# Norm factor through a scratch row, layer outputs on the sync engine, unit sums behind the eviction, a shorter head

## The chip, the cores and the metric

The kernel runs on one core of one Trainium2 chip. The metric is the device time of one execution in microseconds. PE is the matrix engine (PEld its weight loads), DVE the vector engine, ACT the scalar engine, POOL the GpSimd engine, SP the sync engine, which only issues transfers here.

## The reference

A two-layer decoder trunk over 1024 prompt tokens and 32 sample tokens (8 sequences of 4), width 1024, in float32:

```
z = rmsnorm(x, g_norm) @ w_in          # 3328 columns: q 512 | k 128 | v 128 | ga 512 | bg | cg | hc | gc (512 each)
q, k = rope(q), rope(k)
oa = attention(q, k, v)                # window 128, 8 heads on 2 kv heads, sinks; the sample uses a cache
yc = causal_conv(cg * hc)              # depthwise, 3 taps
mix = [oa * silu(ga), bg * yc * silu(gc)]
x = x + mix @ w_out
x = x + sigmoid(x @ w_pg) * (p @ w_pp)
```

After the layers a last norm gives y. Also returned per layer: the last keys and values, the last two conv inputs, and the updated sample caches.

## The kernel before

All activations stand with the model width on the partitions and the 1056 tokens along the free axis, in three chunks of 352 columns. Every big product is done in three passes: x and the weights are split into a high part (`act[..][:, 0]`, `ws[..][:, 0]`) and a low part, and PE runs high*high, high*low and low*high (L469). One *group* is one weight tile on one chunk: 8 x 3 = 24 matmuls of 352 columns into one of four PSUM banks of `ring`, about 3.8 us.

**Stages.** A layer has stage A (26 tiles of w_in, in the order k, q0 to q3, v, then four times cg, hc, gc, bg, then ga0 to ga3; with three chunks each 78 *slots*), stage B (8 tiles of w_out) and stage C (8 tiles of w_pg with w_pp). The engines' programs are written out by hand, slot by slot, and each engine runs its own in order; semaphores join them. SP loads weight tiles into two halves of `stage`; for w_in POOL scales them by g (L444), ACT makes the high part (`split_weights`, L782), POOL the low part (L450), and PE waits for it.

**The norm's factor.** It is not applied to x but to the results of stage A: DVE computes one factor per token in `nr[:, 5, :]` (128 tokens on the partitions, 9 blocks), and `rb` holds it on all partitions along the tokens. Before, DVE made diagonal matrices `diag` from it, and PE multiplied them by a matrix of ones after slot 6 of layer 0 and slot 2 of layer 1 (`broadcast`, L602, L605); ACT copied the result to `rb` (L884 to L887). DVE multiplies the rope tables by `rb` (L1262, L1263, slot 7), and v, cg, hc, gc, ga as it takes them out of their banks (L1247 to L1258).

**The head.** PE turns x block by block (L615), with idle transposes before (L622: 10, then 14). ACT writes the high part of a turned block (L815), DVE the low part (L1080); ACT also splits weight tile 0 after block 0 and tile 1 after block 6. Slot c of layer 0 waits for the low parts of blocks up to 3c+2.

**The units.** Attention of the prompt is cut in 16 units u (a block of 128 queries and one kv head), started in slots 26, 28, 30, 33, 35, 38, ... (`start_of`: 26 + 12u/5), each spread over ten slots around the groups of the second half of A. With s the start:

- slot s-3: ACT (L866 to L868) and DVE (L1206, L1209, `split_low`) write high and low halves of q and k
- slot s: PE scores (L483); ACT (L941) and DVE (`scores_of`, L1176 to L1182) take them and find the maximum
- s+1: ACT exponentials (L854); s+2: DVE sums them (L1156, L1158), ACT scales (L916, the norm)
- s+4: PE turns them (L492), ACT takes the high part (L937); s+5: DVE the low part (`probs_low`, L1217), POOL masks both (L423, L426)
- s+7: PE multiplies by v (`pv`, L507) inside the group, at its fifth tile; ACT shifts one half to the other partitions (`ot`, L932), and DVE adds the two (`take_o`, L1226). The next unit's pv waits for this sum (`o_taken`), since both use the bank pO.

On ACT the norm and the shift stand in the slot's order: exponentials, q and k halves, norm, SiLU of a gate, shift. On DVE the slot began with probs_low, the sums of exponentials and the eviction of the bank, then came split_low, the convolution (hc slots, L1305 to L1309) or a product (gc slots, L1329), and then

```
                    for u in at_slot(s, o=7):
                        if u not in last:
                            take_o(l, u)
                    for u in at_slot(s, scores=0):
                        scores_of(l, u)
```

The sums fall in slots 33 (hc), 35 (hc), 37 (gc), 40 (bg), 42 (cg), 45 (hc), 47, 49, 52, 54, 57, 59, 61, 64, 66 and 69: cycles of five units in twelve slots.

**Layer outputs.** After slot 70 PE turns the last keys and conv inputs, ACT copies them out of PSUM, and ACT issued 13 small transfers of them to the outputs (L964 to L973).

Of the kernel before, what the change touches and what calls it, by code (L numbers as in the profile page):

```python
# [34 lines left out]
def hybrid_trunk(nc, x_prompt, x_sample, cache_k, cache_v, state_conv, p_prompt, p_sample, g_norm, w_in,  # L35
# [40 lines left out]
    BCAST, KC_TURN, SC_TURN, QPACK, V_TURN = (6, 2), 9, 10, 17, 19  # L76
# [7 lines left out]
    R_TABLES, ROPES = 7, (8, 9, 11, 13, 16)  # L84
# [57 lines left out]
    NSQ = B_SLOTS - NCH  # L142
    NTAIL = 5 + 2 * DS
    CONSTS = 16 * (1 + DEPTH * 4)

    with ExitStack() as ctx:
# [123 lines left out]
        def y_stored(b):  # L270
# [8 lines left out]
            ss_done mean_done root_done r_done diag_done bcast_done rb_done  # L279
# [26 lines left out]
        def _(sp):  # L306
            for l in range(DEPTH):
                for f in range(FT):
# [7 lines left out]
                    if w >= 2:  # L316

                        sp.wait_ge(w_lo, w - 1)
                        sp.wait_ge(w_hi, w - 1)
                    if f < NA:  # L320
# [135 lines left out]
        def _(pe):  # L456
# [141 lines left out]
            def broadcast(l):  # L598

                pe.wait_ge(S["diag_done"], l + 1)  # L600
                for b in range(NB):
                    mm = nc.tensor.matmul(pS[:, b * P:(b + 1) * P], ones[:], diag[:, b, :], start=True, stop=True)  # L602
                    if b == 3:
                        mm.then_inc(S["bcast_done"], 1)
                mm = nc.tensor.matmul(pO[:, 0:P], ones[:], diag[:, NB, :], start=True, stop=True)  # L605
                mm.then_inc(S["bcast_done"], 1)
# [22 lines left out]
            idle_turns(aux[:, 3, 0:P], 14)  # L629
            for l in range(DEPTH):  # L630
# [3 lines left out]
                for f in range(NA):  # L634
                    w = l * FT + f
                    for c in range(NCH):
# [19 lines left out]
                        if s == BCAST[min(l, 1)]:  # L656
                            broadcast(l)
                        if s == KC_TURN:
                            pe.wait_ge(S["kc_in"], 16 * (l + 1))
                            pe.wait_ge(S["rb_done"], 3 * (l + 1))  # L660
                            for b in range(DB):
                                mm = nc.tensor.transpose(pS[:, b * P:(b + 1) * P], kside[:, b, :], ident[:])
                            mm.then_inc(S["kc_turned"], 1)
                        if s == SC_TURN:
                            pe.wait_ge(S["sc_in"], 16 * (l + 1))
                            for j in range(4):
# [102 lines left out]
        def _(sc):  # L769
# [41 lines left out]
            for b in range(NB + 1):  # L811
# [4 lines left out]
                if b == 0:  # L816
                    split_weights(0)
# [20 lines left out]
            for l in range(DEPTH):  # L838
# [3 lines left out]
                for s in range(A_SLOTS):  # L842
# [39 lines left out]
                    if s == BCAST[min(l, 1)]:  # L882
                        sc.wait_ge(S["bcast_done"], 2 * l + 1)
                        nc.scalar.activation(rb[:, 0:512], pS[:, 0:512], ACT.Copy).then_inc(S["rb_done"], 1)  # L884
                        sc.wait_ge(S["bcast_done"], 2 * l + 2)
                        nc.scalar.activation(rb[:, 512:SEQ], pS[:, 512:SEQ], ACT.Copy).then_inc(S["rb_done"], 1)
                        nc.scalar.activation(rb[:, SEQ:T], pO[:, P - NS:P], ACT.Copy).then_inc(S["rb_done"], 1)  # L887
# [67 lines left out]
                    if s == TAILS:  # L955
# [9 lines left out]
                        for r in range(2):  # L965
                            o = 2 + DS - 2 + r
                            sc.dma_start(new_conv_sample[l, :, r, :], ctail[o:o + DS * (DB - 1) + 1:DS, :]).then_inc(out, 16)
                        sc.dma_start(new_k_prompt[l, 0].rearrange("k g d -> k (g d)"), ptcp[:, 0, 0:P]).then_inc(out, 16)
                        sc.dma_start(new_v_prompt[l, 0].rearrange("k g d -> k (g d)"), vlast[:]).then_inc(out, 16)
                        for r in range(DS):  # L970
                            sc.dma_start(new_k_sample[l, :, WB - DS + r].rearrange("b g d -> b (g d)"),
                                         ptcp[r:r + DS * (DB - 1) + 1:DS, 0, P:2 * P]).then_inc(out, 16)
                            sc.dma_start(new_v_sample[l, :, WB - DS + r].rearrange("b g d -> b (g d)"),  # L973
                                         vsmp[r:r + DS * (DB - 1) + 1:DS, :]).then_inc(out, 16)
# [60 lines left out]
        def _(ve):  # L1035
# [13 lines left out]
            def norm_scale(n, bs=slice(0, NB + 1)):  # L1049
# [6 lines left out]
                if n < DEPTH:  # L1056
                    link(last)
# [17 lines left out]
            ve.wait_ge(const_made, 5)  # L1075
            for b in range(NB + 1):
# [32 lines left out]
            for l in range(DEPTH):  # L1109
# [6 lines left out]
                else:  # L1116
# [3 lines left out]
                V.tensor_tensor(diag[:], ident[:].rearrange("p (a n) -> p a n", a=1).to_broadcast([P, NB + 1, P]),  # L1120
                                     nr[:, 5, :].rearrange("p (b a) -> p b a", a=1).to_broadcast([P, NB + 1, P]),
                                     ALU.mult).then_inc(S["diag_done"], 1)
# [106 lines left out]
                for s in range(A_SLOTS):  # L1229
# [27 lines left out]
                    elif kind == "ga":  # L1257
                        V.tensor_tensor(gate[:, s % 2, :], src, r, ALU.mult).then_inc(fr, 1)  # L1258
                    if s == R_TABLES:
                        ve.wait_ge(S["rb_done"], 3 * (l + 1))  # L1260
# [183 lines left out]
```

## Time and profile before

| | |
|---|---|
| runs | 1155.02, 1155.00, 1154.49 us; median 1155.0 |
| profiled execution | 1154.99 us; its span, first to last instruction, 1153.1 us |
| PE busy | 1141.4 us (99%) |
| PE weight loads | 1126.5 us (98%) |
| DVE busy | 675.4 us (59%) |
| ACT busy | 500.9 us (43%) |
| POOL busy | 500.2 us (43%) |
| granted clock of PE over the span | 0.999 |

Busy shares are means over the whole span. Matmuls overlap, and their ends are modelled, so PE's share also covers short waits. An engine's row in a timeline shows in brackets how long the engine sat idle before it and what released it.

### The profile page before, as it was taken

How to read it: one execution, taken by the hardware profiler on the slowest of the kernel's cores; microseconds unless marked ns; L12 is line 12 of the kernel's file. 1: busy time of each engine (PE TensorE's matmuls, PEld its weight loads, DVE VectorE, ACT ScalarE, POOL GpSimd, SP SyncE). 2: the span in 40 equal slices, each digit the busy share in tenths (PEclk: the TensorE clock that was granted, in tenths of full speed). 3: DMA queues.
4: the chain of work that ended last, by engine and by line, in shares of the span. 5: the costliest groups of instructions: out<-in, count | busy, mean ns of one | idle time of the engine just before them, and what ended most of it. 6: DMA issues, size and time to landing. Idle time of an engine off the chain costs nothing.

```text
span 1153.1 us, 18898 instructions
## 1 busy us (share of the span) xinstructions
PE 1141.4 (99%) x7321; PEld 1126.5 (98%) x7321; DVE 675.4 (59%) x1230; ACT 500.9 (43%) x1129; POOL 500.2 (43%) x655
## 2 busy tenths in 40 slices
PE   8999999999999999999999999999999999999998
PEld 8999999999999999999999999999999999999997
DVE  3445868888845444455642476878785444444443
ACT  6322556666633221333322146575755322133334
POOL 4574446566643232222455434565656423222220
PEclk9999999999999999999999999999999999999999
DMA  8631111111111212111063311111111212211103
GB/s 241 173 94 55 37 38 37 38 38 37 38 43 56 73 39 69 47 46 42 19 185 85 82 38 38 37 38 37 38 38 38 67 50 57 65 47 46 47 1 151
DMA packets 125920, 70.44 MB, mean 61 GB/s; under 512 B 41108, under 2 KB 121828, under 8 KB 125800
## 3 DMA queue, kind: packets, MB, share of 16 engines
q1 hardware_dynamic: 122976, 63.43, 19.3%
q10 hardware_dynamic: 2856, 5.82, 2.1%
q8 instruction: 58, 0.95, 0.4%
q14 instruction: 30, 0.25, 0.1%
HBM read 59.10 MB, written 6.76 MB: 57 GB/s over the span
## 4 chain that ended last, share of the span: by engine, by line
PE 92%; DVE 6%; ACTq 1%; issue 1%; ACT 1%; POOL 0%; POOLq 0%
PE ring L469 82%; PE aux L507 2%; PE aux L483 2%; DVE yc L1309 2%; PE aux L492 1%; DVE up L1305 1%; PE aux L622 1%; DVE yc L1307 1%; DVE tmp L1252 1%; DVE raw L1226 0%; PE aux L563 0%; DVE kst L1209 0%; PE aux L595 0%; PE aux L556 0%; PE aux L725 0%
## 5 line engine op out<-in xcount | busy, mean ns | idle before, releaser
L469 PE MATMUL ring<-act,ws 128*128 128x352 f32 x6048 | 998.8, 322 | 1.1 <-POOL ws L450 1.1
L469 PEld LDWEIGHTS ring<-act,ws 128*128 128x128 f32 x6048 | 965.7, 188 | 4.8 <-POOL ws L450 1.4
L450 POOL TENSOR_TENSOR ws<-stage,ws 128x256 fp32r<-128x256 f32 x352 | 282.7, 835 | 513.5 <-ACT ws L782 513.5
L791 ACT ACTIVATE act<-tmp 128x352 fp32r<-128x352 f32 x120 | 59.7, 497 | 233.9 <-DVE tmp L1348 143.7
L444 POOL TENSOR_TENSOR stage<-stage,gT 128x256 f32<-128x256 f32 x208 | 143.5, 721 | 26.4 <-DMA stage<-in_w_in_dram 23.5
L782 ACT ACTIVATE ws<-stage 128x1024 fp32r<-128x1024 f32 (+1 forms) x84 | 91.6, 1090 | 42.4 <-PE ring L469 20.2
L1073 DVE TENSOR_TENSOR act<-tmp,act 128x352 fp32r<-128x352 f32 x120 | 71.8, 599 | 54.1 <-ACT act L791 53.4
L1371 DVE TENSOR_TENSOR tmp<-ring,gate 128x352 f32<-128x352 f32 x48 | 25.2, 524 | 85.6 <-ACT gate L1007 85.6
L423 POOL TENSOR_SCALAR_AFFINE_SELECT pw<-pw 128x512 fp32r<-128x512 f32 x56 | 39.3, 704 | 71.1 <-ACT pw L937 63.5
L1346 DVE TENSOR_TENSOR tmp<-ring,act 128x352 f32<-128x352 f32 x48 | 25.2, 525 | 66.8 <-PE ring L469 66.8
L469 PE MATMUL ring<-pT,ws 128*128 128x352 f32 x288 | 53.7, 322 | 0.0
L1007 ACT ACTIVATE gate<-ring 128x352 f32<-128x352 f32 x48 | 22.4, 466 | 63.5 <-PE ring L469 63.5
L469 PEld LDWEIGHTS ring<-pT,ws 128*128 128x128 f32 x288 | 47.2, 188 | 0.0
L921 ACT ACTIVATE gate<-gate 128x352 f32<-128x352 f32 x48 | 23.8, 496 | 51.2 <-DVE gate L1258 26.1
L854 ACT ACTIVATE comb<-comb,st 128x128 f32<-128x128 f32 x64 | 24.9, 391 | 45.7 <-DVE st L1182 45.7
L854 ACT ACTIVATE ptcp<-ptcp,st 128x128 f32<-128x128 f32 x64 | 25.0, 391 | 43.5 <-DVE st L1182 43.5
L426 POOL TENSOR_SCALAR_AFFINE_SELECT pw<-pw 128x1024 fp32r<-128x1024 f32 x28 | 36.0, 1285 | 1.9
L483 PE MATMUL aux<-kst,qst 128*128 128x256 f32 (+1 forms) x256 | 35.9, 283 | 0.0
L1309 DVE SCALAR_TENSOR_TENSOR yc<-up,cwT,yc 128x352 f32<-128x352 f32 (+1 forms) x48 | 34.6, 722 | 1.7
L881 ACT ACTIVATE raw<-ring 128x352 f32<-128x352 f32 x24 | 11.1, 464 | 54.3 <-PE ring L469 54.3
L1209 DVE TENSOR_TENSOR kst<-kT,kst 64x128 fp32r<-64x128 f32 x64 | 33.0, 516 | 2.0
L1270 DVE TENSOR_TENSOR rotq<-rotq,sinT 128x1056 f32<-128x1056 f32 x8 | 10.7, 1340 | 38.8 <-DMA rotq<-raw 38.8
(203 smaller groups left out, 1033.2 us busy)
## 6 DMA issues: line engine op xcount, KB each, us to landing
stage<-in_w_in_dram SPq DMA_DIRECT2D x36, 512.0 KB, 3.9
stage<-in_w_in_dram SPq DMA_DIRECT2D x32, 256.0 KB, 3.9
stage<-in_w_pg_dram SPq DMA_DIRECT2D x16, 512.0 KB, 3.8
rotq<-raw ACTq DMA_DIRECT2D x32, 132.0 KB, 2.5
xnat<-in_x_prompt_dram SPq DMA_DIRECT2D x8, 512.0 KB, 7.5
stage<-in_w_out_dram SPq DMA_DIRECT2D x32, 128.0 KB, 2.9
stage<-in_w_out_dram SPq DMA_DIRECT2D x16, 256.0 KB, 3.1
out_dram<-ynat SPq DMA_DIRECT2D x5, 512.0 KB, 2.7
```

The lines of the kernel that those rows point to most:

```text
L423: pool.affine_select(out=halves[:, 0, own], in_=halves[:, 1, own], fill=0.0, base=0, pattern=[[0, 4], [1, P]], **cur).then_inc(S["masked"], 1)
L426: pool.affine_select(out=halves[:, 1], in_=halves[:, 1], fill=0.0, base=0, pattern=[[0, 8], [-1, P]], **prev).then_inc(S["masked"], 1)
L444: scaled = nc.gpsimd.tensor_tensor(part, part, gT[:, l, k:k + 2].rearrange("p (k a) -> p k a", a=1) .to_broadcast([P, 2, P]), ALU.mult)
L450: rest = nc.gpsimd.tensor_tensor(ws[:, s, 1, k:k + 2, :], stage[:, s, k:k + 2, :], ws[:, s, 0, k:k + 2, :].bitcast(F32), ALU.subtract)
L469: mm = nc.tensor.matmul(out, ws[:, w % 2, wp, kw, :], x[:, xp, kx, cs], start=(i == 0 and wp == 0 and xp == 0), stop=(i == n - 1 and wp == 1))
L483: mm = nc.tensor.matmul(pS4[:, t, keys], qst[:, g, t, :], kst[:, g, part, keys], start=(part == 0), stop=(part == 1))
L782: nc.scalar.activation(ws[:, w % 2, 0, 0:n, :], stage[:, w % 2, 0:n, :], ACT.Copy).then_inc(w_hi, 1)
L791: nc.scalar.activation(dst, tmp[:, s % 2, :], ACT.Copy).then_inc(S["hi_out"], 1)
L854: nc.scalar.activation(cb[:, t, :], cb[:, t, :], ACT.Exp, bias=st[:, 1, t:t + 1], scale=SCALE, accum_out=st[:, 4, t:t + 1]).then_inc(S["ex ...
L1073: V.tensor_tensor(dst, tmp[:, s % 2, :], hi.bitcast(F32), ALU.subtract).then_inc(done, 1)
L1209: V.tensor_tensor(kst[half, gg, 1, key], kT[own, tok], kst[own, gg, 0, key].bitcast(F32), ALU.subtract).then_inc(S["qk_lo"], 1)
L1309: link(V.scalar_tensor_tensor(ytmp[:, c, 0:n], up[:, c * CH + i:c * CH + i + n], w3[i], ytmp[:, c, 0:n], ALU.mult, ALU.add))
```

## The change

1. Factor: `diag` and the 9 matmuls go. PE transposes `nr[:, 5, :]` once (`turn_r`), ACT copies the nine rows to `vlast`, writes them to a scratch row in DRAM by two transfers, waits for these, and issues one transfer that spreads the row over the 128 partitions of `rb`. The rope tables are scaled in slot 8 instead of 7, and the first ropes move by a slot.
2. The 13 output transfers of a layer are issued by SP, ahead of the load of w_out's second tile.
3. DVE's `take_o` stands right behind the eviction of the bank.
4. Head: 8 idle transposes instead of 14 in the second batch; DVE, not ACT, makes the high part of weight tile 0.

```
-    R_TABLES, ROPES = 7, (8, 9, 11, 13, 16)
+    R_TABLES, ROPES = 8, (9, 10, 11, 13, 16)
...
+                    if f == NA + 1:
+                        sp.wait_ge(S["tail_taken"], 3 * (l + 1))
...
+                        sp.dma_start(new_conv_prompt[l, 0], ctail[0:2, :]).then_inc(out, 16)
...
-            def broadcast(l):
-                pe.wait_ge(S["diag_done"], l + 1)
-                for b in range(NB):
-                    mm = nc.tensor.matmul(pS[:, b * P:(b + 1) * P], ones[:], diag[:, b, :], start=True, stop=True)
...
+            def turn_r(l):
+                pe.wait_ge(S["r_ready"], l + 1)
+                nc.tensor.transpose(pO[0:NB + 1, 0:P], nr[:, 5, :], ident[:]).then_inc(S["r_turned"], 1)
...
-            idle_turns(aux[:, 3, 0:P], 14)
+            idle_turns(aux[:, 3, 0:P], 8)
...
-                            pe.wait_ge(S["rb_done"], 3 * (l + 1))
...
-                if b == 0:
-                    split_weights(0)
...
+                        rows = vlast[0:NB + 1, :]
+                        sc.wait_ge(S["r_turned"], l + 1)
+                        if l:
+                            sc.wait_ge(S["tail_out"], 16 * NTAIL * l)
+                        nc.scalar.activation(rows, pO[0:NB + 1, 0:P], ACT.Copy).then_inc(S["r_rows"], 1)
+                        sc.wait_ge(S["r_rows"], l + 1)
+                        sc.dma_start(r_row[l, 0:SEQ].rearrange("(b p) -> b p", p=P), rows[0:NB, :]).then_inc(S["r_out"], 16)
+                        sc.dma_start(r_row[l:l + 1, SEQ:T], rows[NB:NB + 1, P - NS:P]).then_inc(S["r_out"], 16)
+                        sc.wait_ge(S["r_out"], 32 * (l + 1))
+                        sc.dma_start(rb[:], r_row[l:l + 1, :].to_broadcast([P, T])).then_inc(S["rb_done"], 16)
...
-                        sc.wait_ge(S["tail_taken"], 3 * (l + 1))
-                        out = S["tail_out"]
-                        sc.dma_start(new_conv_prompt[l, 0], ctail[0:2, :]).then_inc(out, 16)
...
+            ve.wait_ge(w_scaled, 1)
+            V.tensor_copy(ws[:, 0, 0, 0:KT, :], stage[:, 0, 0:KT, :]).then_inc(w_hi, 1)
...
                     elif kind == "ga":
                         V.tensor_tensor(gate[:, s % 2, :], src, r, ALU.mult).then_inc(fr, 1)
+                    for u in at_slot(s, o=7):
+                        if u not in last:
+                            take_o(l, u)
                     if s == R_TABLES:
...
-                    for u in at_slot(s, o=7):
-                        if u not in last:
-                            take_o(l, u)
                     for u in at_slot(s, scores=0):
```

DVE's program in slot 35 of layer 0 (L1252 is the eviction of the bank, L1226 the sum of unit 1, L1206 and L1209 the low halves of unit 4, L1305 to L1309 the convolution, L1176 the start of scores_of), before:

```order
L1252 TENSOR_TENSOR tmp<-ring,rb 128x352
L1206 TENSOR_TENSOR qst<-raw_61,qst 64x512
L1209 TENSOR_TENSOR kst<-kT,kst 64x128 x2
L1305 TENSOR_TENSOR up<-tmp,yc 128x320
L1307 TENSOR_SCALAR yc<-up,cwT 128x320
L1309 SCALAR_TENSOR_TENSOR yc<-up,cwT,yc 128x320 x2
L1226 TENSOR_TENSOR raw_61<-aux,ptcp 64x4x128
L1176 COPY_PREDICATED comb<-prev_mask,aux 128x512
```

And of the change (its lines are numbered a little higher; L1227 is the sum):

```order
L1253 TENSOR_TENSOR tmp<-ring,rb 128x352
L1227 TENSOR_TENSOR raw_61<-aux,ptcp 64x4x128
L1207 TENSOR_TENSOR qst<-raw_61,qst 64x512
L1210 TENSOR_TENSOR kst<-kT,kst 64x128 x2
L1309 TENSOR_TENSOR up<-tmp,yc 128x320
L1311 TENSOR_SCALAR yc<-up,cwT 128x320
L1313 SCALAR_TENSOR_TENSOR yc<-up,cwT,yc 128x320 x2
L1177 COPY_PREDICATED comb<-prev_mask,aux 128x512
```

The sum has moved past the three low halves and the four steps of the convolution.

DVE's program in slot 37 of layer 0 up to the start of slot 38 (L1254 the eviction, L1329 the product, L1217 probs_low of unit 3 in slot 38), before:

```order
L1254 TENSOR_TENSOR gate<-ring,rb 128x352
L1206 TENSOR_TENSOR qst<-raw_61,qst 64x512
L1209 TENSOR_TENSOR kst<-kT,kst 64x128 x2
L1329 TENSOR_TENSOR yc<-yc,rb 128x352
L1226 TENSOR_TENSOR raw_61<-aux,ptcp 64x4x128
L1217 TENSOR_TENSOR pw_68<-aux,pw_68 128x512
```

And of the change:

```order
L1255 TENSOR_TENSOR gate<-ring,rb 128x352
L1227 TENSOR_TENSOR raw_61<-aux,ptcp 64x4x128
L1207 TENSOR_TENSOR qst<-raw_61,qst 64x512
L1210 TENSOR_TENSOR kst<-kT,kst 64x128 x2
L1333 TENSOR_TENSOR yc<-yc,rb 128x352
L1218 TENSOR_TENSOR pw_68<-aux,pw_68 128x512
```

The sum has moved past the low halves and the product.

ACT's program from the weight split of slot 6 of layer 0 to that of slot 9, in the change (L897 to L902 stand where three copies of 512, 512 and 32 columns from PSUM to `rb` stood; L891 takes q out of a bank, L927 is the shift of q for the rope):

```order
L794 ACTIVATE ws<-stage 128x1024
L891 ACTIVATE raw_61<-ring 128x352
L897 ACTIVATE vlast<-aux 9x128
L899 DMA r_row<-vlast 8x128
L900 DMA r_row<-vlast 1x32
L902 DMA rb<-r_row 128x1056
L927 DMA rotq_63<-raw_61 32x1056 x4
L891 ACTIVATE raw_61<-ring 128x352 x2
L794 ACTIVATE ws<-stage 128x1024
```

Between L900 and L902 ACT waits for the two small transfers, and all that follows waits with it.

## Rows read from the trace of the kernel before

**Rows 1.** Page, part 1: busy us, share of the span and instructions of each engine.

```profile
PE 1141.4 (99%) x7321; PEld 1126.5 (98%) x7321; DVE 675.4 (59%) x1230; ACT 500.9 (43%) x1129; POOL 500.2 (43%) x655
```

**Rows 2.** Waits: engine, tile and line, what it waited for: us, times, longest us.

```profile
ACT act L791 <- issue: 18.0, 2, 9.8
...
PEld aux L507 <- DVE raw L1226: 3.1, 6, 0.7
...
PE ring L469 <- POOL ws L450: 1.1, 1, 1.1
```

**Rows 3.** Timeline, slot 35 of layer 0: start us, us, engine, line, out<-in; brackets: idle before.

```profile
173.98 0.69 DVE L1206 TENSOR_TENSOR qst<-raw,qst 64x512 fp32r<-64x512 f32 x1
174.69 1.39 DVE L1209 TENSOR_TENSOR kst<-kT,kst 64x128 fp32r<-64x128 f32 x2
174.88 0.59 ACT L932 ACTIVATE ptcp<-aux 64x512 f32<-64x512 f32 x1
...
178.60 0.69 DVE L1226 TENSOR_TENSOR raw<-aux,ptcp 64x512 f32<-64x512 f32 x1
...
181.75 0.40 ACT L854 ACTIVATE comb<-comb,st 128x128 f32<-128x128 f32 x1 [4.71 <-DVE st L1182]
```

**Rows 4.** Timeline, slots 37 to 42 of layer 0, all engines.

```profile
186.46 0.68 DVE L1206 TENSOR_TENSOR qst<-raw,qst 64x512 fp32r<-64x512 f32 x1
...
188.78 0.68 DVE L1226 TENSOR_TENSOR raw<-aux,ptcp 64x512 f32<-64x512 f32 x1 [0.45 <-ACT ptcp L932]
...
191.06 1.37 POOL L426 TENSOR_SCALAR_AFFINE_SELECT pw<-pw 128x1024 fp32r<-128x1024 f32 x1
...
193.71 1.09 PE L507 MATMUL aux<-pw,vsa 128*128 128x512 f32 x4
...
202.20 0.69 DVE L1226 TENSOR_TENSOR raw<-aux,ptcp 64x512 f32<-64x512 f32 x1 [0.73 <-ACT ptcp L932]
203.23 1.09 PE L507 MATMUL aux<-pw,vsa 128*128 128x512 f32 x4
```

**Rows 5.** Timeline, sums of slots 52 and 64 and the pv behind them.

```profile
260.65 0.68 DVE L1226 TENSOR_TENSOR raw<-aux,ptcp 64x512 f32<-64x512 f32 x1 [0.74 <-ACT ptcp L932]
261.39 0.72 PE L507 MATMUL aux<-pw,vsb 128*128 128x512 f32 x2
...
315.61 0.69 DVE L1226 TENSOR_TENSOR raw<-aux,ptcp 64x512 f32<-64x512 f32 x1 [0.81 <-ACT ptcp L932]
318.77 1.09 PE L507 MATMUL aux<-pw,vsb 128*128 128x512 f32 x4
```

**Rows 6.** Timeline of the head, 0 to 32 us.

```profile
4.74 3.19 PE L622 MATMUL aux<-ident 128*128 128x128 f32 x14
...
21.04 1.06 ACT L782 ACTIVATE ws<-stage 128x1024 fp32r<-128x1024 f32 x1 [0.37 <-POOL stage L444]
...
23.34 8.91 PE L469 MATMUL ring<-act,ws 128*128 128x352 f32 x54
...
24.19 0.41 DVE L1080 TENSOR_TENSOR act<-ring,act 128x256 fp32r<-128x256 f32 x1
```

**Rows 7.** Chain that ended last, around slot 6 of layer 0: start us, us, what.

```profile
44.66 1.78 PE aux L602 x16
46.66 11.45 PE ring L469 x72
```

**Rows 8.** Transfers by kind (KB each, median us to landing), and DVE's third rope.

```profile
rotq<-raw ACTq DMA_DIRECT2D x32, 132.0 KB, 2.5
sinT<-in_rope_sin_dram SPq DMA_DIRECT2D x2, 528.0 KB, 5.1
78.89 1.26 DVE L1270 TENSOR_TENSOR rotq<-rotq,sinT 128x1056 f32<-128x1056 f32 x1 [10.90 <-DMA rotq<-raw]
```

**Rows 9.** Timeline of DVE, last convolution steps of slots 45 and 46.

```profile
223.04 1.92 DVE L1309 SCALAR_TENSOR_TENSOR yc<-up,cwT,yc 128x352 f32<-128x352 f32 x2
...
229.54 1.20 DVE L1309 SCALAR_TENSOR_TENSOR yc<-up,cwT,yc 128x352 f32<-128x352 f32 x2
```

More of the change, by code:

```diff
@@ L142, in hybrid_trunk @@
     NSQ = B_SLOTS - NCH
+    r_row = nc.dram_tensor("r_row", [DEPTH, T], F32, kind="Internal").ap()
     NTAIL = 5 + 2 * DS
@@ L319, in _ @@
                         sp.wait_ge(w_hi, w - 1)
+                    if f == NA + 1:
+                        sp.wait_ge(S["tail_taken"], 3 * (l + 1))
+                        ctail = comb[:].rearrange("p a n -> p (a n)")[0:2 + NS, :]
+                        out = S["tail_out"]
+                        sp.dma_start(new_conv_prompt[l, 0], ctail[0:2, :]).then_inc(out, 16)
+                        for r in range(2):
+                            o = 2 + DS - 2 + r
+                            sp.dma_start(new_conv_sample[l, :, r, :], ctail[o:o + DS * (DB - 1) + 1:DS, :]).then_inc(out, 16)
+                        sp.dma_start(new_k_prompt[l, 0].rearrange("k g d -> k (g d)"), ptcp[:, 0, 0:P]).then_inc(out, 16)
+                        sp.dma_start(new_v_prompt[l, 0].rearrange("k g d -> k (g d)"), vlast[:]).then_inc(out, 16)
+                        for r in range(DS):
+                            sp.dma_start(new_k_sample[l, :, WB - DS + r].rearrange("b g d -> b (g d)"),
+                                         ptcp[r:r + DS * (DB - 1) + 1:DS, 0, P:2 * P]).then_inc(out, 16)
+                            sp.dma_start(new_v_sample[l, :, WB - DS + r].rearrange("b g d -> b (g d)"),
+                                         vsmp[r:r + DS * (DB - 1) + 1:DS, :]).then_inc(out, 16)
                     if f < NA:
@@ L596, in turn_y @@
                 mm.then_inc(S["y_turned"], 1)
-            def broadcast(l):
-                pe.wait_ge(S["diag_done"], l + 1)
-                for b in range(NB):
-                    mm = nc.tensor.matmul(pS[:, b * P:(b + 1) * P], ones[:], diag[:, b, :], start=True, stop=True)
[L603 to L606, printed above, removed]
+            def turn_r(l):
+                pe.wait_ge(S["r_ready"], l + 1)
+                nc.tensor.transpose(pO[0:NB + 1, 0:P], nr[:, 5, :], ident[:]).then_inc(S["r_turned"], 1)
             def turn_x(b):
@@ L665, in _ @@
                             pe.wait_ge(S["sc_in"], 16 * (l + 1))
+                            pe.wait_ge(S["r_rows"], l + 1)
                             for j in range(4):
@@ L881, in _ @@
                         nc.scalar.activation(dst, bank(g), ACT.Copy).then_inc(free[g % 4], 1)
[L882 to L887, printed above, removed]
+                    if s == R_TURN[min(l, 1)]:
+                        rows = vlast[0:NB + 1, :]
[8 more added lines that the diff above has]
+                        sc.dma_start(rb[:], r_row[l:l + 1, :].to_broadcast([P, T])).then_inc(S["rb_done"], 16)
                     if s == V_TURN:
@@ L961, in _ @@
                           .then_inc(S["tail_taken"], 1)
-                        sc.wait_ge(S["tail_taken"], 3 * (l + 1))
-                        out = S["tail_out"]
-                        sc.dma_start(new_conv_prompt[l, 0], ctail[0:2, :]).then_inc(out, 16)
[L965 to L974, printed above, removed]
                 sums += 1
@@ L1056, in norm_scale @@
                 if n < DEPTH:
-                    link(last)
+                    last.then_inc(S["r_ready"], 1)
                 else:
```

13 lines of the change are left out of this document (5 added, 8 removed).

## The prediction

> **What bounds the kernel now.** I read the busy shares first. PE is busy for 1141.4 of 1153.1 us, DVE for 59% [rows 1]: what PE executes or waits for is the time, and work elsewhere counts only where PE comes to wait for it. So the second view is the list of waits [rows 2]. PE waits for another engine behind its head in two places only: for DVE's sum of a unit (L1226), 3.1 us in 6 waits (of weight loads; some of it lies under the matmuls still running, so I take 2), and once for POOL's low half of a weight tile (L450), 1.1 us. The same list shows ACT held 18.0 us in two stretches by issuing transfers.
>
> The third view, the timeline of the units' part, is the one that decides. DVE and ACT hand each unit to and fro: ACT's exponentials at 181.75 had waited 4.71 us for DVE [rows 3], DVE's sums at 188.78 and 202.20 had waited 0.45 and 0.73 us for ACT's shift [rows 4]. Neither waits for PE there. This loop runs just ahead of PE: the sum that ends at 202.89 is wanted by PE's pv at 203.23, a margin of 0.34 us [rows 4]; the next such pair stands at 261.33 and 261.39, 0.06, and the third at 316.30 and 318.77, 2.47 [rows 5]. A delay that enters the loop reaches PE once it exceeds these. So PE is the bound, with a second one less than half a microsecond behind it.
>
> **The change part by part.**
> Head. Six idle transposes go: 6 x 3.12/14 = 1.3 us, and ACT hands the split of tile 0 to DVE, which has no work before the first low half: a copy of 1024 columns is bounded by four times the 0.41 us of 256 [rows 6] and lies under PE's first x turns and ACT's first high half. But slot 2 of layer 0 needs all low halves of x. The last ends at 24.60 and hangs, through ACT's high halves, on ACT's split of tile 1 at 21.04, which waited for POOL and POOL for that tile's transfer [rows 6]; none of that moves. PE would reach slot 2 at 23.34 + 12 matmuls x 0.159 = 25.25 (12 of slot 1 stand behind the last x turn; 0.159 is 11.45/72 [rows 7]). So the head gives at most 25.25 - 24.60 = 0.65; I take 0.6, and 0 as the other end (tile 1 a little later).
>
> Factor. From the start of the 18 passes to the next group is 46.66 - 44.66 = 2.00 us in layer 0 [rows 7], and layer 1 has the same instructions. One transpose takes their place, at most the 0.22 of a slow idle one [rows 6]: 1.8 x 2 = 3.6 saved, PE being without a gap there. In exchange ACT copies nine rows, issues two small writes, waits for them, and issues the spread, which DVE waits for at its tables. Two transfers in series: the small ones bounded by the 2.5 us of a 132 KB shift and the 528 KB one by the 5.1 of a table [rows 8], with issues some 9 us. Queued behind ACT's wait are the q evictions, the shift transfers and a weight split; behind DVE's are the ropes. PE needs a slot's bank again four slots later (15 us), and DVE waited 10.90 us for a shift after the second rope [rows 8]: both cover it. Cost 0, 2 us if a split slips.
>
> Outputs. The 13 issues leave ACT (9.8 us in layer 0). PE's 1.1 us behind POOL's L450 was their echo, once in the whole run [rows 2]: 1.1 saved in layer 0, 0 in layer 1. On SP they stand before the load of w_out's second tile, which is wanted two tiles later (about 23 us); the same 10 us there are hidden. Without that cover they would cost up to 1.1 per layer again.
>
> Units' sum. It moves from the end of the slot to right behind the bank's eviction, so DVE now waits for ACT's shift (L932) *before* the work that used to fill this wait. Slot 35: the low halves of the next split began at 173.98; now the sum waits for the shift's end, 174.88 + 0.59 = 175.47, takes 0.7, and they begin at 176.25, 2.27 later; the sum's 0.73 is gone from the end; scores_of, which followed it at 179.3, starts 1.5 later [rows 3]. Slot 37: low halves and a product run from 186.46 to 188.33, then DVE idles 0.45 until the sum at 188.78; with the sum first they follow it, and what stands behind (probs_low) starts 188.33 - 186.46 = 1.9 later again, since the sum waited for ACT already and can't come sooner [rows 4]. Together 3.4. Bounds: the convolution moves against POOL's work. Its two last steps took 1.92 us while POOL ran L450 and 1.20 while it didn't [rows 9], some 60% on 2.5 us; the low halves of the keys (1.39) could shrink by half [rows 3]: so 0.7 less to 1.1 more, 2.7 to 4.5.
>
> The Trainium skill (SBUF — State Buffer, section "SBUF: two separate sides") says that a DVE instruction with two SBUF inputs and a GpSimd instruction that reads SBUF exclude each other for their whole length. Rows 9 agree in kind. By that rule the moved convolution, which would lie wholly under POOL's L450, costs the upper end, and the sum below would be some 4 us higher.
>
> What is late next: probs_low of slot 38, POOL's mask that ends at 192.43 (now 195.8), and PE's third pv matmul, due 0.5 us into the pv at 193.71: PE stands 1.6 late. The chain goes on through exponentials, norm and shift to the sum at 202.20, which ends at 206.3 instead of 202.89 for a pv at 203.23: PE is 3.1 late [rows 4]. The second cycle (slots 47, 49, 52) has the same instructions and a margin of 0.06: 3.3 [rows 5]. In slots 42 and 54 the sum passes the low halves alone (2.1 us, 173.98 to 176.08) [rows 3]; most lies in later margins; I take 0.3 each, 0 to 1. In the third cycle no unit starts at slot 64, so only the product is passed: 1.5 + 0.5 stays under 2.47 [rows 5], and PE keeps the gain of its lost wait, 0.4. So a layer loses 3.1 + 3.3 + 0.6 - 0.4 = 6.6, and two 13.2; the waits of rows 2 are inside these differences. Bounds, with 2.7 and 4.5 in place of 3.4: 2 x (2.4 + 2.6 - 0.4) = 9.2 and, with 1 each for slots 42 and 54 and 0.5 for the third cycle, 2 x (4.2 + 4.4 + 2 + 0.5) = 22.
>
> Sum: -0.6 - 3.6 - 1.1 + 13.2 = +7.9. The profiled execution took 1154.99 us, its span 1153.1, the median of three is 1155.0, so the same sum holds for all: 1163. Ends: 9.2 - 5.4 = +4 and, with the head's 0 and a slipped split, 22 - 4.7 + 2 = +19; I end the case's own range at 1159 to 1170.
>
> **The rivals.**
> Faster: the loop has slack that I don't see. The sum's mechanism is what the waits of rows 2 ask for: pv waits for it, and it comes some 3 us sooner in slots 35, 47 and 59. If DVE's delay of 3.4 were taken up by idle time of ACT and DVE before the sums of slots 40 and 52, PE would keep all gains: 0.6 + 3.6 + 1.1 + 2 = 7.3, 1148. It decides at a delay under 0.4 us in the first cycle. Against it: in rows 4 each link waits for the one before. The Trainium skill's rule to improve the engine with the highest occupancy first (Perfetto Trace Analysis, "Identifying the Most-Contended Engine") would have it so: less work and fewer waits on PE, so less time.
>
> Half: only slots 37 and 49 cost (1.9 each), since at slots 35 and 47 ACT's shift comes sooner relative to DVE than in this trace. Then PE loses 1.9 - 0.34 and 1.9 - 0.06, less 0.4, 3.0 a layer: +6 - 5.3, 1155.7; 1154 to 1158.
>
> Transfers: the small writes land late among weight loads, ACT holds the split of the next tile past its time, and PE waits for it at slot 9 or 6. The 5.1 us of rows 8 in place of 2.5 twice would still fit; it decides at some 5 us more. PE's loss then, 2 to 4 a layer, with the gains intact: 1155 - 7.3 + 6 = 1154, or 1169 upon the forecast.
>
> **How the numbers follow.** Forecast 0.60; faster by the hidden loop 0.24; half 0.10; transfers late 0.06, mostly beside the forecast. A measurement here tells 0.2% (2.3 us) from no change. Faster: 0.24 and a little of the two others, 0.27. Same: most of half, 0.08. Slower: 0.65. The range has to reach from the forecast's end to the hidden loop, as the latter holds more than 0.2: 1147 to 1170; the forecast's own is 1159 to 1170.
>
> **What would show it.** Right: DVE idle before L1227 (the sum) of about 1.5 us in slots 35 and 47 and over 2 in 37 and 49, released by ACT's shift; PE waiting at pv of slots 38 to 54 for POOL's mask or DVE's sum, some 3 us a cycle; slot 59's part free; slots 6 and 2 two us shorter at the transpose; no wait at 355; slot 2 starting at about 24.6. Wrong: PE gapless through the units' part, with DVE's delay ended by slot 40; or a wait of PE for L450 at slots 6 to 12, which would be the transfers.

## The result, and the profile after

The changed kernel takes 1168.6 us (median of 4 runs, 1166.6 to 1169.0), the kernel before 1155.0 on the same chip, so by the medians it is 13.6 us slower. The ratio with its 95% interval is 1.0109, 1.0093 to 1.0125, which is 12.6 us. The profiled execution took 1168.83 us with a span of 1166.9. The forecast was 1163, its range 1147 to 1170.

The page of the changed kernel, busy times and the shares of the chain that ended last:

```profile
PE 1141.5 (98%) x7281; PEld 1126.2 (97%) x7281; DVE 667.6 (57%) x1229; ACT 498.5 (43%) x1124; POOL 499.3 (43%) x655
...
PE 78%; DVE 11%; ACT 7%; issue 2%; DMA 1%; SPq 0%; POOL 0%; DVEq 0%
```

PE executes 40 matmuls fewer than in [rows 1] and is busy just as long. The chain tells more: before, PE's share was 92% and DVE's 6%. Now 18% of the span ran through DVE and ACT. The list of waits says where (engine, tile and line, what it waited for: us, times, longest us). Before, the chain's shares and the wait at the sum were these:

```profile
PE 92%; DVE 6%; ACTq 1%; issue 1%; ACT 1%; POOL 0%; POOLq 0%
...
DVE raw L1226 <- ACT ptcp L932: 13.0, 16, 1.2
```

And these are the waits of the changed kernel:

```profile
DVE raw L1227 <- ACT ptcp L947: 42.7, 26, 3.1
...
DVE sinT L1266 <- DMA rb<-r_row: 28.3, 2, 14.3
...
PE aux L509 <- DVE pw L1218: 14.8, 8, 3.0
...
PE aux L524 <- DVE raw L1227: 1.3, 2, 0.7
```

DVE's sum (now L1227) waits 42.7 us for ACT's shift (now L947); before it was 13.0 in 16. PE has a new wait, 14.8 us in 8: at the turn of a unit (L509), for DVE's probs_low (L1218). PE's old wait for the sum at pv (L524; before L507, with 1.3 us in 4 waits of its own beside those of the weight loads in [rows 2]) has not grown, and the 1.1 us behind POOL's low half is gone.

The timeline of the first of these waits, slots 35 to 39 of layer 0, with the head and slot 6 ahead of it and slot 75 behind it (start us, us, engine; idle time before in brackets):

```profile
25.07 19.35 PE L486 MATMUL ring<-act,ws 128*128 128x352 f32 x120 [1.00 <-DVE act L1084]
...
170.78 0.49 DVE L1253 TENSOR_TENSOR tmp<-ring,rb 128x352 f32<-128x352 f32 x1
172.82 0.69 DVE L1227 TENSOR_TENSOR raw<-aux,ptcp 64x512 f32<-64x512 f32 x1 [1.55 <-ACT ptcp L947]
...
174.44 3.21 POOL L467 TENSOR_TENSOR ws<-stage,ws 128x256 fp32r<-128x256 f32 x4 [2.00 <-ACT ws L794]
175.36 0.92 DVE L1309 TENSOR_TENSOR up<-tmp,yc 128x320 f32<-128x320 f32 x1
176.31 0.75 DVE L1311 TENSOR_SCALAR yc<-up,cwT 128x320 f32<-128x320 f32 x1
177.09 1.73 DVE L1313 SCALAR_TENSOR_TENSOR yc<-up,cwT,yc 128x320 f32<-128x320 f32 x2
178.86 0.75 DVE L1177 COPY_PREDICATED comb<-prev_mask,aux 128x512 f32<-128x512 uint32 x1
...
184.91 0.52 DVE L1255 TENSOR_TENSOR gate<-ring,rb 128x352 f32<-128x352 f32 x1
187.72 0.68 DVE L1227 TENSOR_TENSOR raw<-aux,ptcp 64x512 f32<-64x512 f32 x1 [2.29 <-ACT ptcp L947]
188.44 1.12 DVE L1207 TENSOR_TENSOR qst<-raw,qst 64x512 fp32r<-64x512 f32 x1
...
190.78 0.69 DVE L1218 TENSOR_TENSOR pw<-aux,pw 128x512 fp32r<-128x512 f32 x1
...
191.62 1.09 PE L509 MATMUL aux<-ident,comb 128*128 128x128 f32 x4 [2.51 <-DVE pw L1218]
192.36 3.29 PE L486 MATMUL ring<-act,ws 128*128 128x352 f32 x12
...
352.68 19.56 PE L486 MATMUL ring<-act,ws 128*128 128x352 f32 x122
```

The two waits of DVE are the predicted ones, 1.55 in slot 35 and 2.29 in slot 37. PE then stands still for 2.51 us at the turn of unit 4, because probs_low of unit 3 begins only at 190.78: both use one bank, and the turn waits until the unit before has been read out of it.

The chain around slot 6 answers to [rows 7]:

```profile
44.42 0.11 PE aux L618
44.53 11.54 PE ring L486 x72
```

And the windows of the same trace show something that no row of before had (the stretch, then for how many us PE, PEld, DVE, ACT and POOL were busy, the granted clock, and the DMA engines' share and GB/s):

```profile
192.50:194.50 2.00, 2.00 (x8) 2.00 (x8) 1.28 (x3) 1.98 (x4) 1.35 (x1) 0.50 0.03 8
195.00:199.00 4.00, 4.00 (x27) 3.82 (x26) 2.22 (x6) 3.69 (x14) 4.00 (x7) 1.00 0.01 3
...
587.40:590.30 2.90, 2.90 (x12) 2.90 (x11) 0.89 (x5) 0.56 (x2) 0.84 (x2) 0.50 1.14 385
...
823.20:825.20 2.00, 2.00 (x9) 2.00 (x8) 1.28 (x3) 1.98 (x4) 1.34 (x2) 0.50 0.00 0
```

In three stretches the granted clock is 0.50, the lower of its two levels, 1.2 GHz, and a matmul takes 0.29 us instead of 0.16. Two stand behind a wait of PE at a turn, the third at the start of layer 1.

### The profile page after: what moved, and what is told of

Read it like the earlier page. It is cut to its first block, busy times and chain, and to the rows that moved or that the text cites. A ratio compares the mean times of both kernels' runs of the same rounds, so it can differ in the third digit from the quotient of the medians.

```text
span 1166.9 us, 18819 instructions
## 1 busy us (share of the span) xinstructions
PE 1141.5 (98%) x7281; PEld 1126.2 (97%) x7281; DVE 667.6 (57%) x1229; ACT 498.5 (43%) x1124; POOL 499.3 (43%) x655
## 4 chain that ended last, share of the span: by engine, by line
PE 78%; DVE 11%; ACT 7%; issue 2%; DMA 1%; SPq 0%; POOL 0%; DVEq 0%
PE ring L486 72%; DVE yc L1313 2%; DVE st L1179 1%; PE aux L524 1%; DVE kst L1210 1%; DVE qst L1207 1%; DMA stage<-in_w_in_dram 1%; DVE raw L1227 1%; PE aux L500 1%; ACT ptcp L947 1%; ACT ptcp L864 1%; ACT comb L864 1%; ACT comb L931 1%; ACT ptcp L931 1%; DVE up L1309 1%
## 5 line engine op out<-in xcount | busy, mean ns | idle before, releaser
L467 POOL TENSOR_TENSOR ws<-stage,ws 128x256 fp32r<-128x256 f32 x352 | 279.9, 827 | 506.0 <-ACT ws L794 505.1
L461 POOL TENSOR_TENSOR stage<-stage,gT 128x256 f32<-128x256 f32 x208 | 146.9, 737 | 29.4 <-DMA stage<-in_w_in_dram 26.4
L1227 DVE TENSOR_TENSOR raw<-aux,ptcp 64x512 f32<-64x512 f32 x32 | 22.0, 688 | 42.7 <-ACT ptcp L947 42.7
L1259 DVE TENSOR_TENSOR gate<-ring,rb 128x352 f32<-128x352 f32 x24 | 12.6, 525 | 42.8 <-PE ring L486 42.8
L891 ACT ACTIVATE raw<-ring 128x352 f32<-128x352 f32 x24 | 11.1, 464 | 57.9 <-PE ring L486 52.9
L443 POOL TENSOR_SCALAR_AFFINE_SELECT pw<-pw 128x1024 fp32r<-128x1024 f32 x28 | 33.0, 1179 | 1.9
```

Source lines behind the costliest of these rows:

```text
L443: pool.affine_select(out=halves[:, 1], in_=halves[:, 1], fill=0.0, base=0, pattern=[[0, 8], [-1, P]], **prev).then_inc(S["masked"], 1)
L461: scaled = nc.gpsimd.tensor_tensor(part, part, gT[:, l, k:k + 2].rearrange("p (k a) -> p k a", a=1) .to_broadcast([P, 2, P]), ALU.mult)
L467: rest = nc.gpsimd.tensor_tensor(ws[:, s, 1, k:k + 2, :], stage[:, s, k:k + 2, :], ws[:, s, 0, k:k + 2, :].bitcast(F32), ALU.subtract)
L1227: V.tensor_tensor(raw[m][own, :, b * P:(b + 1) * P], pO[own, :].rearrange("p (t n) -> p t n", t=4), ot[own, :].rearrange("p (t n) -> p t n ...
```

## The experiments

Times are medians; those of the kernel before differ by up to 0.13% from chip to chip, so kernels are compared by their ratios to the kernel before on the same chip.

**The theory**: the early sum waits for ACT's shift, DVE's low halves, convolution and probs_low come later by that wait, and PE waits for them. **Rivals**: the transfers and the outputs on SP disturb the units' part (1); the new order on DVE costs by itself, since the convolution now lies under POOL's work, whatever the sum waits for (2); the norm is as much wanted as the sum (3).

### One part alone, and all parts but that one

The first kernel is the one before with the sum moved, by the edit shown, and nothing else; the second is the changed one with this edit undone:

```
+                    for u in at_slot(s, o=7):
+                        if u not in last:
+                            take_o(l, u)
                     if s == R_TABLES:
...
-                    for u in at_slot(s, o=7):
-                        if u not in last:
-                            take_o(l, u)
                     for u in at_slot(s, scores=0):
```

> The kernel before with one edit: DVE's sum of a unit stands right behind the bank's eviction; factor, outputs and head as before. Theory (the sum, put ahead of DVE's other work of the slot, waits there for ACT's shift; DVE runs late by it, and PE waits for DVE's probs_low at the next unit's turn): the four groups of stalls of the changed kernel come back, some 17.7 us of waits and some 4 us of slower matmuls behind them, and nothing is gained elsewhere but the waits for the sum: 1174, 1170 to 1178; DVE's wait for ACT at the sum about 43 us in 26 against 13.0 in 16. Rival 1 (the transfers or the outputs on SP disturb the units' part and the sum is innocent): 1153 to 1155, DVE's wait at the sum near 13 us.

> The changed kernel with DVE's sum of a unit back at the slot's end; factor, outputs and head as changed. Theory: the waits at the turns vanish and the other parts give what the prediction took for them, 0.6 + 3.6 + 1.1 = 5.3: 1149.7, 1148 to 1152. Rival 1 (transfers or outputs are guilty): 1167 to 1170, with PE's waits at the turns still there.

Measured: the sum alone 1173.1, ratio 1.0151 (1.0137 to 1.0165), 17.4 us slower. All but the sum 1149.5, ratio 0.9954 (0.9941 to 0.9968), 5.3 us faster; the terms for head, factor and outputs added up to 5.3. The waits with the sum alone (its lines are those of before, L1226 the sum, L492 the turn):

```profile
DVE raw L1226 <- ACT ptcp L932: 42.6, 26, 3.1
...
PE aux L492 <- DVE pw L1217: 14.8, 8, 3.4
```

Their sums and counts are those of the changed kernel to a tenth, although this kernel has neither its transfers nor its outputs on SP. Rival 1 falls. Without the early sum the timeline reads:

```profile
171.25 0.49 DVE L1253 TENSOR_TENSOR tmp<-ring,rb 128x352 f32<-128x352 f32 x1
...
174.44 0.39 DVE L1308 TENSOR_SCALAR yc<-up,cwT 128x320 f32<-128x320 f32 x1
174.86 1.50 DVE L1310 SCALAR_TENSOR_TENSOR yc<-up,cwT,yc 128x320 f32<-128x320 f32 x2
174.92 3.43 POOL L467 TENSOR_TENSOR ws<-stage,ws 128x256 fp32r<-128x256 f32 x4 [1.51 <-ACT ws L794]
177.12 0.76 DVE L1177 COPY_PREDICATED comb<-prev_mask,aux 128x512 f32<-128x512 uint32 x1
...
183.70 0.53 DVE L1255 TENSOR_TENSOR gate<-ring,rb 128x352 f32<-128x352 f32 x1
...
187.19 0.67 DVE L1218 TENSOR_TENSOR pw<-aux,pw 128x512 fp32r<-128x512 f32 x1
...
189.12 0.60 PE L509 MATMUL aux<-ident,comb 128*128 128x128 f32 x4
...
205.23 0.52 DVE L1250 TENSOR_TENSOR yc<-ring,rb 128x352 f32<-128x352 f32 x1
...
212.05 0.68 DVE L1218 TENSOR_TENSOR pw<-aux,pw 128x512 fp32r<-128x512 f32 x1
...
212.88 0.62 PE L509 MATMUL aux<-ident,comb 128*128 128x128 f32 x4
```

Beside the changed kernel's rows this gives the delays. From the eviction to scores_of in slot 35: 177.12 - 171.25 = 5.87, with the early sum 178.86 - 170.78 = 8.08, so 2.2 later. From the eviction of slot 37 to probs_low: 3.49, now 190.78 - 184.91 = 5.87, so 2.4 later. These rows also give the margins that the prediction did not look up: probs_low ends at 187.86 for a turn at 189.12, 1.3 us, and at 212.73 for one at 212.88 (the turn ahead of slot 45), 0.15.

### Taking the wait away: the shift ahead of the norm

ACT's program in the changed kernel, in which the shift stood behind the norm:

```
+                    for u in moved_by(s):
+                        ...
+                        nc.scalar.activation(ot[own, :], pO[other, :], ACT.Copy).then_inc(S["o_shifted"], 1)
                     for u in at_slot(s, norm=2):
...
-                    for u in moved_by(s):
-                        ...
                     for u in at_slot(s, turn=4):
```

> The changed kernel with the sum early, and ACT's shift of that unit put ahead of the norm of the unit in the same slot, so that the sum need not wait for the norm. Theory (the wait for ACT's shift is the cost): DVE's wait at the sum falls from 42.7 us to under 15, PE's waits at the turns for probs_low fall from 14.8 to under 5, 1148 to 1156. Rival 2 (the order on DVE is the cost by itself: the low halves and the convolution come later and under POOL's work, whatever the sum waits for): waits at the turns stay near 10 us or more, 1161 to 1168. Rival 3 (the norm, now later by the shift, is as much wanted as the sum): the waits move to the exponentials or the turn's wait for ACT, and the time stays above 1160.

Measured 1147.1, ratio 0.9928 (0.9915 to 0.9940): some 21 us under the changed kernel, 8 under the one before, the fastest of all. Its waits:

```profile
DVE raw L1227 <- ACT ptcp L932: 11.6, 10, 1.8
...
PE aux L509 <- DVE pw L1218: 0.3, 1, 0.3
```

The order on DVE is that of the changed kernel, row for row; only what the sum waits for comes sooner, and the 14.8 us at the turns become 0.3. This is the decisive run: the cost is the wait for the shift, not the place of the sum. Rivals 2 and 3 fall as causes of the whole. The time is 0.9 us under the range expected.

The counterpart keeps this shift and puts the sum back to the slot's end:

```
-                    for u in at_slot(s, o=7):
-                        if u not in last:
-                            take_o(l, u)
                     if s == R_TABLES:
...
```

> The changed kernel with ACT's shift ahead of the norm, and DVE's sum at the slot's end. Theory: what helps is that the sum no longer waits for the shift, so the position on DVE matters little once the shift is early: DVE's wait at the sum under 5 us, PE's waits for the sum (3.0 us in 6 without this) nearly gone or still there by the work ahead of it: 1147 to 1149.5. Rival (the early sum is worth something of its own once the shift is early, as pv waits for it): 1148.5 to 1150, 1 to 2.5 over the kernel with both.

Measured 1153.0, ratio 0.9982 (0.9973 to 0.9991), 3.2 us *over* the kernel with no early sum: above what either theory expected. Slot 35 in DVE's and POOL's rows:

```profile
171.41 0.49 DVE L1253 TENSOR_TENSOR tmp<-ring,rb 128x352 f32<-128x352 f32 x1
...
174.69 3.47 POOL L467 TENSOR_TENSOR ws<-stage,ws 128x256 fp32r<-128x256 f32 x4 [1.12 <-ACT ws L794]
...
175.02 1.85 DVE L1310 SCALAR_TENSOR_TENSOR yc<-up,cwT,yc 128x320 f32<-128x320 f32 x2
176.91 0.69 DVE L1227 TENSOR_TENSOR raw<-aux,ptcp 64x512 f32<-64x512 f32 x1
```

With the shift first ACT fills its wait for the norm and splits the weight tile sooner; POOL's low half then starts 174.69 - 171.41 = 3.28 after the eviction instead of 3.67. It now begins before the two last steps of the convolution and not during the first of them, and these take 1.85 instead of 1.50. The sum behind them is late for pv by that: the list of waits has 4.5 us there, against 1.3 in 4 without the shift first.

```profile
PE aux L524 <- DVE raw L1227: 4.5, 6, 1.3
```

The six are the pv that wait for the sums of the hc slots 35, 47 and 59, in both layers. So the shift first and the sum early pay together, and neither pays alone. That the convolution's price is the reason is shown by the rows of slot 35 alone.

### Where in the slot, and in which slots

In the next kernel the sum is early in no slot; in hc slots it stands between the low halves and the convolution, elsewhere at the end:

```
+                    for u in at_slot(s, o=7):
+                        if u not in last and kind == "hc":
+                            take_o(l, u)
                     if kind == "hc":
                         ve.wait_ge(fr, uses(g % 4, g + 1))
...
```

> The changed kernel with the sum moved within DVE's slot: in slots that hold a convolution (hc) it stands behind the low halves and ahead of the convolution, in all others at the slot's end. By the rows of before, ACT's shift of slot 35 ends at 175.47 and the low halves end near 176, so the sum should wait for nothing there. Theory: no wait at the turns, and the 3.1 us that pv waited for the sum in the kernel before shrink too: 1147 to 1150, at or up to 2 us under the kernel with all but the early sum. Rival 2 (any delay of the convolution costs, since it then lies under POOL's work): 1152 or more, and more than 2 us over the kernel with all but the early sum.

Measured 1149.7, ratio 0.9949 (0.9937 to 0.9962), the same as with the sum at the end. There is no wait at a turn of any size, although the convolution comes later and lies under POOL's work, which speaks against rival 2 as well. But there is no gain that the ratios tell either: in slot 35 the sum starts 2.14 us behind the first low half instead of 4.63, and the convolution behind it, now under POOL's low half, takes 0.49 + 0.74 + 1.85 = 3.08 instead of 2.39.

Four kernels have the sum early in some slots only, by a condition in the two loops:

```
                     for u in at_slot(s, o=7):
-                        if u not in last:
+                        if u not in last and kind == "hc":
                             take_o(l, u)
...
```

> The changed kernel with the sum early in the hc slots alone (33, 35, 45, 47, 57, 59) and at the slot's end in all others. Base without early sums: 1149.5. Theory, by the prediction's own terms: a delay of 1.5 us in slots 35 and 47, less the margins of 0.34 and 0.06, 2.6 a layer, less 0.4 for the sum that comes sooner, so some 4.4 over the base: 1154, 1151 to 1157. Rival (the whole cost sits in the gc slots, where the sum comes last anyway): 1149 to 1150.5. Rival (the whole cost sits here, because low halves and convolution are passed together): 1163 or more.

Measured 1154.0, ratio 0.9990 (0.9981 to 0.9999): 4.2 us over the kernel with no early sum, as the terms gave (4.4).

> The changed kernel with the sum early in all slots but hc. Theory, by the prediction's own terms: a delay of 1.9 us in slots 37 and 49 and 0.3 in slots 42 and 54, less the margins and the 0.4, 3.6 a layer: some 7.2 over 1149.5, 1156.7, 1153 to 1160; the two parts together should fall short of the 19.1 of the whole, since each has the margin to itself once. Rival (the cost sits in the hc slots): 1149 to 1151.

Measured 1164.0, ratio 1.0081 (1.0067 to 1.0095): 14.7 us over it, twice what the terms gave. So terms of these slots were wrong, and the next two kernels divide them.

> The changed kernel with the sum early in the gc slots alone (37, 49, 61), at the slot's end in all others. The kernel with the sum early in all slots but hc was some 14 us over the one with no early sum, where the prediction's terms gave 7; its waits at the turns in slots 40 and 52 and the pv behind them make 4.6 a layer, those at slots 45 and 57 2.7. Theory (the latter belong to the early sums of slots 42 and 54, cg): here 2 x 4.6 over 1149.5, 1158.5, 1156 to 1160.5, and no wait at the turns of slots 45 and 57. Rival (they are echoes of the delay in slots 37 and 49): 1163 to 1164, with these waits.

Measured 1160.2, ratio 1.0044 (1.0032 to 1.0057), 10.4 over, and no wait at the turns ahead of slots 45 and 57, so those waits are no echoes. But the terms of the prediction for slots 37 and 49 alone were 3.0 a layer, 6.0 (its rival "half"). In the first cycle of this run's trace probs_low comes 5.87 behind the eviction of slot 37 instead of 3.49, 2.4 later where 1.9 was taken; PE is 1.3 later behind the turn ahead of slot 40 and 2.2 behind the pv of slot 42.

> The changed kernel with the sum early in the cg slots alone (42, 54). Theory (these sums have a cost of their own that the prediction put at 0.3 each: DVE waits there for ACT's shift, and the turn two slots on has a margin of 0.2 us only): waits of 1.2 to 1.5 at the turns of slots 45 and 57 in each layer, 1149.5 + 5.4: 1155, 1153 to 1156. By the prediction's own term, 1149.5 + 1.2: 1150.7. Rival (echoes): 1149 to 1150.

Measured 1155.8, ratio 1.0008 (0.9999 to 1.0017), 6.2 over. In the profiled execution some 1.5 us of it is a stretch at the lower clock at the start of layer 1, which the profile without early sums does not have. Its rows in slot 42 and behind:

```profile
204.79 0.52 DVE L1250 TENSOR_TENSOR yc<-ring,rb 128x352 f32<-128x352 f32 x1
208.28 0.68 DVE L1227 TENSOR_TENSOR raw<-aux,ptcp 64x512 f32<-64x512 f32 x1 [2.97 <-ACT ptcp L947]
...
212.92 0.68 DVE L1218 TENSOR_TENSOR pw<-aux,pw 128x512 fp32r<-128x512 f32 x1
...
213.75 0.63 PE L509 MATMUL aux<-ident,comb 128*128 128x128 f32 x4 [1.14 <-DVE pw L1218]
```

DVE idles 2.97 us ahead of the low halves. From the eviction (204.79; without the early sum 205.23) to probs_low it is 8.13 us instead of 6.82, 1.3 later, and the turn with the margin of 0.15 waits 1.14 us for it. The sums of slots 42 and 54 cost on their own.

By the starts of PE's turns in the profiled executions, without the stretch at the start of layer 1, the sums of the hc, gc and cg slots alone cost 3.5, 9.4 and 5.1 us, and all of them together in the changed kernel 17.8: the parts add up.

### The clock behind a wait

PE's program in the changed kernel:

```
                     for u in at_slot(s, turn=4):
+                        if u in (4, 9):
+                            pe.wait_ge(free[(g0 + s + 1) % 4], (g0 + s + 1) // 4)
+                            idle_turns(ring[:, (g0 + s + 1) % 4, 0:P], 20)
                         turn(l, u)
```

> The changed kernel, with 20 idle transposes of PE (some 2.2 us by 0.109 each) ahead of the waiting turns of units 4 and 9 in both layers, into the bank that the next group starts anew; nothing else differs, so PE's work starts no sooner and its waits there shrink by what the idle transposes take. Theory: the matmuls at 0.293 us behind these turns come from PE having stood still; they vanish there, and the time falls by the 1.1 and 1.3 us they cost in the profiled execution: 1166 to 1167.5. Rival (the slow matmuls have nothing to do with the wait): they stay, 1168.5. Rival (the idle transposes delay the turn): 1169 to 1171.

Measured 1167.7, ratio 1.0111 (1.0097 to 1.0124): no different from the changed kernel. PE's rows:

```profile
188.80 2.35 PE L634 MATMUL ring<-ident 128*128 128x128 f32 x20
191.48 0.63 PE L509 MATMUL aux<-ident,comb 128*128 128x128 f32 x4 [0.33 <-DVE pw L1221]
```

And the windows behind the turn of unit 4 in layer 0 and that of unit 9 in layer 1, the two that the lower clock had followed:

```profile
192.10:194.50 2.40, 2.40 (x16) 2.31 (x15) 1.68 (x4) 2.13 (x4) 1.67 (x3) 1.00 0.00 0
822.60:825.00 2.40, 2.40 (x15) 2.22 (x14) 1.68 (x3) 2.38 (x4) 1.74 (x2) 1.00 0.02 7
```

With PE at work up to the turn, the clock is 1.00 behind it, where it was 0.50; one execution of each was profiled. So the lower clock came with PE's standing still, as far as one pair of profiles can show. But the time did not fall with it. The waits at the turns and at pv are these:

```profile
PE aux L509 <- DVE pw L1221: 7.3, 8, 1.3
...
PE aux L524 <- DVE raw L1230: 2.6, 4, 0.7
```

14.8 less four times 2.35 would be 5.4 at the turns, and those at pv grew from 1.3 to 2.6. So PE waited again for what the matmuls gained: in the units' part of either layer it loses 8.9 us against the kernel without early sums, with the slow matmuls and without them. While DVE and ACT set the pace, slower matmuls inside the loop cost nothing here. The stretch at the start of layer 1 came in this execution too, and in the profiles of 2 of the other 10 experiments; what decides it stays open.

### The cover of the transfers

In the changed kernel without early sums the row is copied once more:

```
+                        sc.dma_start(r_row2[l:l + 1, :], r_row[l:l + 1, :]).then_inc(S["r_out"], 16)
+                        sc.wait_ge(S["r_out"], 48 * (l + 1))
-                        sc.dma_start(rb[:], r_row[l:l + 1, :].to_broadcast([P, T]))...
+                        sc.dma_start(rb[:], r_row2[l:l + 1, :].to_broadcast([P, T]))...
```

> The changed kernel with no early sums, and the norm factor's row copied once more in DRAM, behind the two small writes and ahead of the spread, with a wait between: one more transfer in series, some 2 us by the 2.0 that the two small writes took from issue to the spread's issue. ACT is held that much longer and rb comes that much later; DVE waits for rb 16 instead of 14.3 us. Theory (the transfers are hidden, with room to spare): same as the kernel without it, 1149.5, within 1. Rival (the cover is nearly spent): 1151.5 to 1154, with PE waiting between slots 6 and 12 for a low half of a weight tile or a bank.

Measured 1151.1, ratio 0.9964 (0.9951 to 0.9976) against 0.9954 (0.9941 to 0.9968) without it: no difference that this tells, though the median lies 1.6 over 1149.5, between what the theory and the rival expected. The profiled executions took 1149.03 and 1149.32, and in the units' part of both layers PE runs 0.2 to 0.3 us ahead of the run without the copy. DVE's wait grew as it should, from 28.6 us in 2:

```profile
DVE sinT L1266 <- DMA rb<-r_row: 32.4, 2, 16.3
```

and PE shows no wait for a low half or a bank. The transfers are hidden, with some 2 us to spare at least.

## Why the prediction was right, point by point

**Head**, 0.6: PE reached slot 2 early and waited 1.00 us for the low halves of x, as the prediction had it; by the chain it came 44.66 - 44.42 = 0.24 sooner to the end of slot 6. In the kernels with the same head slot 2 starts between 24.3 and 25.1; the term holds in its bounds of 0 to 0.65.

**Factor**, 1.8 a layer: from 46.66 - 44.66 = 2.00 [rows 7] to 44.53 - 44.42 = 0.11, so 1.9. The transfers cost nothing, as said, although DVE stood 14.3 us at its tables for them.

**Outputs**, 1.1: the wait at 355.57 is gone; PE runs through for 19.56 us from 352.68, and the slot that had waited, 75, starts at 361.11 in this stretch.

These three together were 5.3, and 5.3 by the ratio. What the early sum would do was 13.2. By the ratios it is 17.9 in the changed kernel (1.0109 against 0.9954) and 17.4 on the kernel before.

**The mechanism** was right: the sum waits for ACT's shift, DVE passes the wait on, the loop of DVE and ACT was near the bound, and PE pays. The sizes were not. The table has what PE lost a layer in the changed kernel, by how much later it starts the turns than in the kernel without early sums (profiled executions, us):

| early sums of slots | taken | layer 0 | layer 1 |
|---|---|---|---|
| 35 and 37 | 3.1 | 4.2 | 3.6 |
| 42 | 0.3 | 0.9 | 1.5 |
| 47 and 49 | 3.3 | 4.0 | 4.7 |
| 54 | 0.3 | 1.2 | 0.5 |
| pv that no longer waits for a sum | -0.4 | -1.4 | -1.4 |
| together | 6.6 | 8.9 | 8.9 |

**The delay** on DVE was 2.2 + 2.4 = 4.6 where 3.4 was taken, and 4.5 the upper bound. In slot 35 the step that made it too small is the convolution's price: its four steps took 0.92 + 0.75 + 1.73 = 3.40, against 0.50 + 0.39 + 1.50 = 2.39 at the old place, as they now lie under POOL's low half (174.44 to 177.65); the low halves ahead of them gave some of it back. Slot 37 has no convolution; there the low half of q took 1.12 instead of the 0.68 of [rows 4]. By the rule of the Trainium skill (SBUF — State Buffer, section "SBUF: two separate sides") the prediction had the convolution's sign, and some 4 us as an estimate of the whole price. The trace agrees in kind (3.40 instead of 2.39), and no run separates what of it reached PE. With the shift first the four steps took 3.16 in slot 35 as well, and PE lost nothing by it.

**The place** where PE pays was wrong. The prediction followed the chain over the mask to pv; PE stood at the turn instead, one step earlier, since the turn shares a bank with the probs_low of the unit before. The margins there, 1.3 and 0.15, were in the trace and were not read. For slots 42 and 54, where the prediction said "most lies in later margins" and took 0.3 each, with 1 as the upper end, the margin was 0.15. The run with those slots alone lost 1.2 to 1.3 at each, by the starts of the groups behind these turns: 2.5 a layer for 0.6, and 2.0 to 2.1 in the changed kernel. For slots 37 and 49 the place made little difference, as the delay reached pv two slots on all the same.

So the terms that were mis-sized are the delay (4.6, with 4.5 as its upper end) and slots 42 and 54 (1.2 to 1.3 alone, with 1 as the upper end). One error went the other way: the pv that had waited for the sums of slots 35, 47 and 59 start 1.4 us a layer sooner, and 0.4 was taken. That the time is still inside the range, 1.4 us under its upper end, is in part luck.

**The clock** was not foreseen: some 4 us in the profiled execution (three stretches of some 9 matmuls, 0.13 more each, and a turn and pv at that clock). The run with idle transposes shows that the two behind turns were no net loss, and the third, some 1.5 us at the start of layer 1, comes also in the profile of the kernel with the sum ahead of the convolution, which has no such waits.

**The rivals of the prediction.** The hidden loop (1148) needed a delay under 0.4 us; it was 4.6. The rule of the Trainium skill (Perfetto Trace Analysis, "Identifying the Most-Contended Engine") points at PE, at 99% busy; less work for PE and fewer waits on its last input did help, by 5.3, but this trace does not bear the rule out for the whole change: the occupancy of DVE, 59%, hid that its loop with ACT was the second bound. "Half" fell with the run with the hc slots alone, which has a cost of 4.2. Late transfers fell with the sum alone and with the row copied twice.

## What to carry to other kernels

An instruction moved forward in an in-order engine moves its wait forward too: look up what its input is released by, and if it comes later, everything that used to fill the wait is late by the difference; with the producer put first the move paid here (1168.6 to 1147.1). Before pricing such a delay, list every semaphore that the waiting engine's instructions name, shared buffers included, and read the margin at each from the trace, not only at the wait that the profile shows today. Busy shares didn't show the second bound here: a loop of two engines at 59% and 43% was within 0.2 us of it in places.

## What the runs showed of the hardware

The granted clock fell to half at waits of PE of 2.5 to 3.4 us, and not at each: two of the four such waits in the changed kernel were followed by matmuls at 0.29 us, two by matmuls at 0.16; with the sum alone it was three of four. Filling the wait with 2.35 us of idle transposes kept it at 1.00 in both places. And a TENSOR_SCALAR of DVE on one tensor in SBUF took 0.75 us under POOL's subtraction, 0.39 without it, so not only steps with two tensors slow down.
